# Two perceptrons with seven-product chunks: weight splits grouped five to a chunk, sums of the activations placed elsewhere

## The chip, the cores and the metric

The kernel runs on one core of one Trainium2 chip. The metric is the device time of one execution in microseconds (us). TensorE (PE) multiplies, VectorE (DVE) and ScalarE (ACT) work element by element, GpSimd (POOL) adds weight blocks here, and SyncE (SP) issues the weight loads. All five run their own instruction lists in order and meet only through semaphores.

## The reference, cut to what matters

The program is two transformer blocks of depth two each. The change touches only the two perceptrons of the second block, which is this function, applied to the normalised stream and added back with a gate:

```python
def squared_relu_mlp(h, w1, w2):
    return jnp.square(jax.nn.relu(h @ w1)) @ w2
...
x = x + g2 * squared_relu_mlp(modulate(rms_norm(x, norm_mlp[i]), sh2, sc2), mlp_w1[i], mlp_w2[i])
if not last:
    ...
    ctx = ctx + cg2 * squared_relu_mlp(modulate(rms_norm(ctx, norm_mlp[i]), csh2, csc2), mlp_w1[i], mlp_w2[i])
```

The stream `x` has 512 tokens of 1024 features, `ctx` has 256 tokens, the hidden layer has 4096 units, and everything is float32. The first perceptron (layer 0) serves both streams, 768 columns in all; the second (layer 1) serves `x` alone, 512 columns.

## The kernel before, in words

Float32 accuracy comes from splitting. Each operand is written as a high part (ACT copies it to the type that TensorE multiplies fast) and a low part (DVE subtracts the high part from the original), and each product is three matmuls: high by high, high by low, low by high.

The hidden layer is worked off in 16 chunks of 256 units, in class `Perceptron`. For each chunk there is an "up" (`h @ w1` for 256 units, squared relu) and a "down" (times `w2`, added to the stream). PE's order is up(0), then up(c), down(c-1) for c = 1 to 15, then down(15) (`tensor`). ACT (`scalar`) and DVE (`vector`) follow the same order, each with its own list.

Chunks 0 to 3 (`plain = 4`) are multiplied plainly. Chunks 4 to 15 use seven products of half-size blocks in place of eight: the weight tile of a chunk is cut in blocks a11, a12, a21, a22 of 512 columns (two halves of units by two halves of the features), and POOL forms four sums of them (`pool`, lines 2888 to 2894), the activations are cut likewise, and four sums of activation quarters are needed once per layer (`fold_steps`, ten additions on DVE, line 2875; `fold_high` on ACT, line 2902; `fold_low` on DVE, line 2906). The activations' sums must be there before up(4). The fourth of them is written over a quarter of the activations that only the plain chunks read, so its high part waits until the last plain up is multiplied (`self.used`).

Before up(c+2) the seven weight blocks are split: ACT runs `up_high` seven times (line 2936, 512 columns each) at the end of its down(c), and DVE runs `up_low` (line 2941), one after each of its first seven additions of down(c). In plain chunks there are two such splits of 1024 columns.

DVE's down(c) is the point that the text comes back to. PE produces the down result in eight blocks, o = 0 to 7. For each, DVE adds the block to the stream (line 3140; in layer 0 a second addition for `ctx_x`), after o = 1 it forms the low part of the other half of the next hidden activations (`rest`, line 3087), and after each addition it does one `up_low`. PE's block o may overwrite a PSUM bank only when an earlier addition is done: in layer 1 block o waits for the addition of block o-4, in layer 0 of block o-2 (`lag`, waits on `x_done`). So block 7 of layer 1 waits for addition 3, and block 5 of layer 0 waits for addition 3 too.

In DVE's up(c) of a seven-product chunk the order is: `down_low` for the first half of the down weights (line 2954), `combine` with product 2 (line 3118), `down_low` for the second half, `combine` with product 5, `square` of the first hidden half (line 3122), `combine` with product 6, `rest` of the first half, `combine` with product 7, `square` of the second half. Then ACT makes the second half's high part (line 3028) and goes on to `up_high`.

SP (`load`) issues the up weights of chunk c+2 only after the last `up_low` of chunk c+1, behind the down weights of chunk c. POOL starts its four sums of a chunk when that load has landed.

The buffers of the activations' sums (`spare`, `self.fold`) lie over columns 2048 to 3583 of the split weights `Uh` and `Ul`, in which blocks 4 to 6 of seven stand. So for chunk 4 the first `up_high` that writes there must wait for the last `fold_low` (`t_lo`, 4).

Of the kernel before, what the change touches and what calls it, by code (L numbers as in the profile page):

```python
# [22 lines left out]
ACT = mybir.ActivationFunctionType  # L23
ALU = mybir.AluOpType
# [16 lines left out]
CH2 = FF2 // 256  # L41
# [12 lines left out]
def program(nc, io):  # L54
# [11 lines left out]
    with top:  # L66
# [2696 lines left out]
        class Perceptron:  # L2763
# [5 lines left out]
            def __init__(self, ctx, S, xs, early, first_use_of_banks, gains, scratch, tail, give_early):  # L2769
# [4 lines left out]
                n, half = self.n, self.half  # L2774
# [7 lines left out]
                self.ah, self.al = sb(ctx, "a_hi", [128, 4, n], F32R), sb(ctx, "a_lo", [128, 4, n], F32R)  # L2782
                self.mid = scratch[:, 0:2 * n].rearrange("p (a n) -> p a n", a=2)
                self.sums = [scratch[:, 2 * n + 512 * k:2 * n + 512 * k + 512] for k in range(3)]
                at = 0
# [18 lines left out]
            def entry(self, e):  # L2804

                return 2 * (e - 1) if e <= self.plain else 2 * (self.plain - 1) + 7 * (e - self.plain)

# [52 lines left out]
            def fold_steps(self, dve, first, last):  # L2860

                q, (a, b) = (lambda part, k, m: self.quarter(part, k, m).bitcast(F32)), self.fold
                steps = ((a, q(0, 0, 1), q(0, 0, 0), ALU.subtract), (a, a, q(1, 0, 1), ALU.add),
                         (a, a, q(1, 0, 0), ALU.subtract), (b, q(0, 1, 1), a, ALU.subtract),
                         (b, b, q(1, 1, 1), ALU.add), (b, b, q(0, 1, 0), ALU.subtract),
                         (b, b, q(1, 1, 0), ALU.subtract), (a, q(0, 1, 1), q(0, 0, 1), ALU.subtract),
                         (a, a, q(1, 1, 1), ALU.add), (a, a, q(1, 0, 1), ALU.subtract))
                for n in range(first, last):
                    if n == 0:
                        dve.wait_ge(self.scaled[0], self.scaled[1])  # L2870
                    if n == 5:
                        dve.wait_ge(self.t_lo, 2)
                    if n:
                        dve.wait_ge(self.folded, n)
                    dve.tensor_tensor(*steps[n]).then_inc(self.folded, 1)  # L2875
# [19 lines left out]

            ADDED = {2: 2, 3: 3, 4: 4, 5: 1}

            def fold_high(self, act, t):
                act.wait_ge(self.folded, (3, 5, 10, 10)[t])
                if t == 3:  # L2900
                    act.wait_ge(self.used, 2 * self.plain)
                act.activation(self.combination(0, t), self.fold[t % 2], ACT.Copy).then_inc(self.t_hi, 1)
# [6 lines left out]
            def parts_of(self, e):  # L2909
                return 7 if self.plain <= e < CH2 else 2  # L2910

            def place(self, e, i):

                a = 512 * i if self.plain <= e < CH2 else 1024 * i
                return slice(a, a + (512 if self.plain <= e < CH2 else 1024))

            def up_high(self, act, e, i):
                if not self.plain <= e < CH2:
                    act.wait_ge(self.up_in[i], 16 * e)
                    if e == CH2:  # L2920
                        act.wait_ge(self.product, 7 * (e - 1 - self.plain) + 2 * i + 2)
                    elif e > 1:
                        act.wait_ge(self.used, 2 * (e - 1) + i + 1)
                    act.activation(self.Uh[:, self.place(e, i)], self.raw[:, i, :], ACT.Copy).then_inc(self.up_hi, 1)
                    return
                if i in self.ADDED:
                    act.wait_ge(self.added, 4 * (e - self.plain) + self.ADDED[i])
                else:
                    act.wait_ge(self.up_in[i // 6], 16 * e)
                if e > self.plain:  # L2930
                    act.wait_ge(self.product, 7 * (e - 1 - self.plain) + i + 1)
                elif i >= 4:
                    act.wait_ge(self.t_lo, 4)
                else:
                    act.wait_ge(self.used, 2 * self.plain)
                act.activation(self.Uh[:, self.place(e, i)], self.source(i), ACT.Copy).then_inc(self.up_hi, 1)  # L2936

            def up_low(self, dve, e, i):
                dve.wait_ge(self.up_hi, self.entry(e) + i + 1)
                src = self.source(i) if self.plain <= e < CH2 else self.raw[:, i, :]  # L2940
                dve.tensor_tensor(self.Ul[:, self.place(e, i)], src, self.Uh[:, self.place(e, i)].bitcast(F32),  # L2941
                                  ALU.subtract).then_inc(self.up_lo, 1)
# [14 lines left out]
            def tensor(self, pe, h_ready):  # L2957

                def up(c):
# [16 lines left out]
                    for i, bank in enumerate(self.BANKS):  # L2976
                        pe.wait_ge(self.up_lo, self.entry(c) + i + 1)
                        if i in (3, 4, 5):
# [44 lines left out]
            def scalar(self, act):  # L3023
# [6 lines left out]
                def up(c):  # L3030
                    if c < self.plain:
                        for j in range(2):
# [7 lines left out]
                            high(c, j)  # L3040
                            if c == 1:
                                self.fold_high(act, j)
                            if c == 3 and j == 0:
                                self.fold_high(act, 2)
                        return
# [16 lines left out]
                def down(c):  # L3062
# [7 lines left out]
                    for i in range(self.parts_of(c + 2)):  # L3070
                        if c + 2 == self.plain and i == 4:
                            self.fold_high(act, 3)
                        self.up_high(act, c + 2, i)
# [7 lines left out]
            def vector(self, dve):  # L3081
# [8 lines left out]
                def up(c):  # L3090
                    if c < self.plain:
                        for j in range(2):
                            if c == 1:
                                self.fold_steps(dve, (0, 3)[j], (3, 5)[j])
                            if c == 2 and j == 0:
                                self.fold_low(dve, 1)
                                self.fold_steps(dve, 5, 6)
                            if c == 3 and j == 0:
                                self.fold_steps(dve, 8, 10)
                            if c:  # L3100
# [3 lines left out]
                            if c == 0 or j == 0:  # L3104
                                rest(c, j)
                            if c == 2 and j == 0:
                                self.fold_steps(dve, 6, 7)
                        if c == 3:
                            self.fold_low(dve, 2)
                        return  # L3110
# [25 lines left out]
                def down(c):  # L3136
                    for o in range(8):
# [10 lines left out]
                        if c < CH2 - 1 and o < self.parts_of(c + 2):  # L3148
                            if c + 2 == self.plain and o == 4:
                                self.fold_low(dve, 3)  # L3150
                            self.up_low(dve, c + 2, o)
                        if c == 0 and o == 4:
                            self.fold_low(dve, 0)
                        if c == 1 and o == 4:
                            self.fold_steps(dve, 7, 8)

# [537 lines left out]
```

## Time and profile before

| what | us |
|---|---|
| median of three runs (3800.34 to 3805.57) | 3803.15 |
| the profiled execution | 3803.46 |
| its span in the profile | 3801.6 |
| PE busy | 3682.5 (97%) |
| DVE busy | 2586.5 (68%) |
| ACT busy | 1438.4 (38%) |
| POOL busy | 328.6 (9%) |

The granted clock of TensorE is 0.994 of full speed over the span (2.4 GHz is the upper level). Layer 0's perceptron lies at about 2470 to 2990 us of the span and layer 1's at about 3440 to 3795 us. A timeline line gives start, duration, engine and line, operation, written tile <- read tiles, shape and count; the bracket behind it is the idle time of the engine before it and what ended that. PEld is TensorE's weight load, which runs ahead of its matmul. Rows that start one after the other on an engine can overlap by some 0.07 us, because the next instruction starts while the last one drains.

### The profile page before, as it was taken

What the parts mean: (1) busy time and instruction counts of PE and PEld (TensorE: products, weight loads), DVE (VectorE), ACT (ScalarE), POOL (GpSimd) and SP (SyncE); (2) the same over time, 40 slices, a digit from 0 to 9 for tenths busy, and PEclk for the clock granted to TensorE, in tenths of its full rate; (3) what the DMA queues carried; (4) which work ended last, traced back from release to release, by engine and by line L of the source; (5) the groups of instructions that cost most, each with busy time, mean ns of one, the idle gap of its engine ahead of it and who ended that gap; (6) DMA issues with size and microseconds to landing.
All of it is one profiled execution on the core that took longest, in us unless ns stands there. A gap on an engine that the chain in (4) does not pass through costs nothing. (4 is left out here: it accounts for less than half of the span.)

```text
span 3801.6 us, 52485 instructions
## 1 busy us (share of the span) xinstructions
PE 3682.5 (97%) x19210; PEld 3102.1 (82%) x19210; DVE 2586.5 (68%) x4522; ACT 1438.4 (38%) x2574; POOL 328.6 (9%) x460
## 2 busy tenths in 40 slices
PE   8999999999999999999999999999999999999999
PEld 6888777888888877888877899888999868687887
DVE  6767674767766767567666378377777674647987
ACT  4223354222422234532224467333222454534432
POOL 0000021000000001200000011101112100001221
PEclk9999999999999999999999999999999999999999
DMA  6443312443444322134422121111112110002232
GB/s 249 134 132 100 111 34 96 145 132 119 145 134 133 115 71 74 67 121 136 133 75 77 49 58 44 38 68 56 67 67 70 65 47 1 28 29 83 95 107 82
DMA packets 96048, 341.38 MB, mean 90 GB/s; under 512 B 10815, under 2 KB 13247, under 8 KB 95068
## 3 DMA queue, kind: packets, MB, share of 16 engines
q1 hardware_dynamic: 73728, 264.96, 20.8%
q0 software_dynamic: 17152, 63.66, 5.2%
q10 hardware_dynamic: 4956, 9.90, 0.7%
q8 instruction: 138, 2.26, 0.2%
q14 instruction: 74, 0.61, 0.1%
HBM read 335.64 MB, written 7.39 MB: 90 GB/s over the span
## 5 line engine op out<-in xcount | busy, mean ns | idle before, releaser
L268 PE MATMUL ps<-h_hi,w_hi 128*128 128x512 f32 (+1 forms) x2194 | 861.0, 392 | 14.2 <-DVE w_lo L223 7.9
L269 PE MATMUL ps<-h_lo,w_hi 128*128 128x512 f32 (+1 forms) x2194 | 850.1, 387 | 0.0
L270 PE MATMUL ps<-h_hi,w_lo 128*128 128x512 f32 (+1 forms) x2194 | 849.8, 387 | 0.0
L223 DVE TENSOR_TENSOR w_lo<-w_first_raw,w_hi 128x1024 fp32r<-128x1024 f32 x243 | 297.2, 1224 | 311.7 <-ACT w_hi L208 311.5
L208 ACT ACTIVATE w_hi<-w_first_raw 128x1024 fp32r<-128x1024 f32 x241 | 254.8, 1058 | 652.1 <-PE ps L270 645.1
L268 PEld LDWEIGHTS ps<-h_hi,w_hi 128*128 128x128 f32 x2194 | 413.2, 188 | 107.0 <-DVE w_lo L223 12.5
L269 PEld LDWEIGHTS ps<-h_lo,w_hi 128*128 128x128 f32 x2194 | 413.4, 188 | 84.5 <-issue 3.4
L270 PEld LDWEIGHTS ps<-h_hi,w_lo 128*128 128x128 f32 x2194 | 413.0, 188 | 84.8
L268 PE MATMUL ps<-a_hi,w_hi 128*128 128x512 f32 x752 | 292.7, 389 | 6.7 <-DVE x L863 6.7
L269 PE MATMUL ps<-a_lo,w_hi 128*128 128x512 f32 x752 | 291.1, 387 | 0.0
L270 PE MATMUL ps<-a_hi,w_lo 128*128 128x512 f32 x752 | 291.0, 387 | 0.0
L268 PE MATMUL ps<-a_hi,w_early_hi 128*128 128x512 f32 x720 | 258.4, 359 | 11.8 <-DVE ctx_x L3140 7.3
L863 DVE SCALAR_TENSOR_TENSOR x<-ps,x 128x512 f32<-128x512 f32 x352 | 229.6, 686 | 40.4 <-PE ps L270 40.4
L269 PE MATMUL ps<-a_lo,w_early_hi 128*128 128x512 f32 x720 | 256.2, 356 | 0.0
L270 PE MATMUL ps<-a_hi,w_early_lo 128*128 128x512 f32 x720 | 255.2, 354 | 0.0
L208 ACT ACTIVATE w_hi<-w_raw 128x1024 fp32r<-128x1024 f32 x121 | 128.0, 1058 | 320.5 <-PE ps L270 317.9
L3140 DVE SCALAR_TENSOR_TENSOR x<-ps,mod,x 128x512 f32<-128x512 f32 x256 | 190.6, 748 | 47.6 <-PE ps L270 47.4
L223 DVE TENSOR_TENSOR w_lo<-w_raw,w_hi 128x1024 fp32r<-128x1024 f32 x121 | 148.0, 1223 | 109.0 <-ACT w_hi L208 109.0
L1109 ACT ACTIVATE arena<-arena,nm 128x768 f32<-128x768 f32 (+3 forms) x160 | 130.9, 818 | 171.6 <-DVE nm L1137 171.5
L758 ACT ACTIVATE a_hi<-val 128x512 fp32r<-128x512 f32 x88 | 55.6, 632 | 323.3 <-DVE val L833 323.3
L268 PEld LDWEIGHTS ps<-a_hi,w_hi 128*128 128x128 f32 x752 | 141.2, 188 | 41.6 <-DVE x L863 10.2
L268 PEld LDWEIGHTS ps<-a_hi,w_early_hi 128*128 128x128 f32 x720 | 136.0, 189 | 39.5 <-DVE x L3140 11.4
(369 smaller groups left out, 7154.8 us busy)
## 6 DMA issues: line engine op xcount, KB each, us to landing
w_first_raw<-in_w_first SPq DMA_DIRECT2D x213, 512.0 KB, 3.4
w_raw<-in_w_first SPq DMA_DIRECT2D x105, 512.0 KB, 3.4
shared<-in_w_ada POOLq DMA_DIRECT2D x96, 512.0 KB, 4.6
w_first_raw<-in_w_mlp SPq DMA_DIRECT2D x64, 512.0 KB, 3.5
w_raw<-in_w_mlp SPq DMA_DIRECT2D x64, 512.0 KB, 4.2
w_first_raw<-in_w_even SPq DMA_DIRECT2D x16, 512.0 KB, 3.5
near_stage<-in_near POOLq DMA_DIRECT2D x32, 256.0 KB, 2.9
w_first_raw<-in_w_odd SPq DMA_DIRECT2D x16, 512.0 KB, 3.5
```

The source lines that it names most:

```text
L208: act.activation(self.slot(n)[0], self.raw(n), ACT.Copy).then_inc(self.hi_done, 1)
L223: dve.tensor_tensor(lo, self.raw(n), hi.bitcast(F32), ALU.subtract).then_inc(self.lo_done, 1)
L268: pe.matmul(out, lhs[0], rhs[0], start=start, stop=False)
L269: pe.matmul(out, lhs[0], rhs[1], start=False, stop=False)
L270: return pe.matmul(out, lhs[1], rhs[0], start=False, stop=stop)
L758: act.activation(self.hi[0][:, 2 * (c % 2) + j, :], self.val[0][:, j, :], ACT.Copy).then_inc(self.hi_done, 1)
L863: m = dve.scalar_tensor_tensor(out=stream["x"][:, o, :], in0=ps[:, self.down_bank(8 * c + o, s), 0:stream["n"]], scalar=self.gains(s, o), ...
L1109: act.activation(self.row(u, 0, n), self.row(u, 0, n), ACT.Exp, bias=tmp["nm"][:, u % 16:u % 16 + 1], scale=-1.0, accum_out=tmp["sums"][:, ...
L3140: m = dve.scalar_tensor_tensor(out=x["x"][:, o, :], in0=ps[:, self.down_bank(8 * c + o, s), 0:x["n"]], scalar=self.gains(s, o), in1=x["x"] ...
```

## The change

It does two things. First, the ten additions for the activations' sums are ordered and placed otherwise: the third sum (t = 2) is now formed before the fourth (t = 3), and single steps stand behind additions 3 and 6 of down(0) and down(1), or behind `rest` in up(1) to up(3), where before five stood in up(1) and two in up(3). Second, the seven blocks of a chunk's weights are split in five parts, `PARTS`: a11 with a12 (1024 columns), a21+a22 (512), two of POOL's sums that lie next to each other (1024, `two_sums`), the third sum (512), a22 (512). ACT and DVE then run five splits where they ran seven, and DVE's five stand behind additions 0 to 4. For chunk 4 the third part already reaches the buffers of the activations' sums, so `fold_high(3)` and `fold_low(3)` stand before it instead of before the fifth of seven.

```diff
+                self.two_sums = scratch[:, 2 * n + 512:2 * n + 1536]
...
-                return 2 * (e - 1) if e <= self.plain else 2 * (self.plain - 1) + 7 * (e - self.plain)
+                return 2 * (e - 1) if e <= self.plain else 2 * (self.plain - 1) + 5 * (e - self.plain)
...
-                         (b, b, q(1, 1, 1), ALU.add), (b, b, q(0, 1, 0), ALU.subtract),
-                         (b, b, q(1, 1, 0), ALU.subtract), (a, q(0, 1, 1), q(0, 0, 1), ALU.subtract),
-                         (a, a, q(1, 1, 1), ALU.add), (a, a, q(1, 0, 1), ALU.subtract))
+                         (b, b, q(1, 1, 1), ALU.add), (a, q(0, 1, 1), q(0, 0, 1), ALU.subtract),
+                         (a, a, q(1, 1, 1), ALU.add), (a, a, q(1, 0, 1), ALU.subtract),
+                         (b, b, q(0, 1, 0), ALU.subtract), (b, b, q(1, 1, 0), ALU.subtract))
...
-                    if n == 5:
-                        dve.wait_ge(self.t_lo, 2)
+                    if n in (5, 8):
+                        dve.wait_ge(self.t_lo, 1 if n == 5 else 2)
...
-            ADDED = {2: 2, 3: 3, 4: 4, 5: 1}
+            PARTS = ((0, 2), (2, 3), (3, 5), (5, 6), (6, 7))
+            ADDED = {1: 2, 2: 4, 3: 1}
...
-                act.wait_ge(self.folded, (3, 5, 10, 10)[t])
+                act.wait_ge(self.folded, (3, 5, 8, 10)[t])
...
-                a = 512 * i if self.plain <= e < CH2 else 1024 * i
-                return slice(a, a + (512 if self.plain <= e < CH2 else 1024))
+                a, b = self.PARTS[i] if self.plain <= e < CH2 else (2 * i, 2 * i + 2)
+                return slice(512 * a, 512 * b)
+
+            def part(self, i):
+                return (self.raw[:, 0, :], self.source(2), self.two_sums, self.source(5), self.source(6))[i]
...
-                    act.wait_ge(self.product, 7 * (e - 1 - self.plain) + i + 1)
-                elif i >= 4:
+                    act.wait_ge(self.product, 7 * (e - 1 - self.plain) + self.PARTS[i][1])
+                elif i >= 2:
                     act.wait_ge(self.t_lo, 4)
...
-                act.activation(self.Uh[:, self.place(e, i)], self.source(i), ACT.Copy).then_inc(self.up_hi, 1)
+                act.activation(self.Uh[:, self.place(e, i)], self.part(i), ACT.Copy).then_inc(self.up_hi, 1)
...
-                        pe.wait_ge(self.up_lo, self.entry(c) + i + 1)
+                        pe.wait_ge(self.up_lo, self.entry(c) + (1, 1, 2, 3, 3, 4, 5)[i])
...
-                            if c == 1:
-                                self.fold_high(act, j)
-                            if c == 3 and j == 0:
-                                self.fold_high(act, 2)
+                            if (c, j) in ((1, 1), (2, 0), (3, 0)):
+                                self.fold_high(act, c - 1)
...
-                        if c + 2 == self.plain and i == 4:
+                        if c + 2 == self.plain and i == 2:
                             self.fold_high(act, 3)
...
-                            if c == 1:
-                                self.fold_steps(dve, (0, 3)[j], (3, 5)[j])
-                            if c == 2 and j == 0:
-                                self.fold_low(dve, 1)
-                                self.fold_steps(dve, 5, 6)
-                            if c == 3 and j == 0:
-                                self.fold_steps(dve, 8, 10)
+                            if j == 0 and c:
+                                self.fold_steps(dve, *((0, 2), (4, 6), (9, 10))[c - 1])
...
-                            if c == 2 and j == 0:
-                                self.fold_steps(dve, 6, 7)
-                        if c == 3:
-                            self.fold_low(dve, 2)
+                            if j == 0 and c in (1, 2):
+                                self.fold_steps(dve, *((2, 3), (6, 7))[c - 1])
+                            if j == 0 and c > 1:
+                                self.fold_low(dve, c - 1)
...
-                            if c + 2 == self.plain and o == 4:
+                            if c + 2 == self.plain and o == 2:
                                 self.fold_low(dve, 3)
...
-                        if c == 0 and o == 4:
+                        if c == 0 and o == 3:
+                            self.fold_steps(dve, 3, 4)
+                        if c == 0 and o == 6:
                             self.fold_low(dve, 0)
-                        if c == 1 and o == 4:
-                            self.fold_steps(dve, 7, 8)
+                        if c == 1 and o in (3, 6):
+                            self.fold_steps(dve, 7 + o // 6, 8 + o // 6)
```

## Rows read from the trace of the kernel before

**Rows 1.** Stretches with seven-product chunks: length, busy time of each engine, clock, DMA.

```profile
2640.00:2900.00 260.00, 260.00 (x1493) 242.90 (x1492) 184.84 (x273) 75.96 (x126) 51.86 (x34) 1.00 0.20 67
3560.00:3790.00 230.00, 228.18 (x1386) 201.43 (x1385) 203.20 (x266) 85.61 (x153) 53.75 (x36) 1.00 0.26 88
```

**Rows 2.** Timeline of PEld, layer 0: weight loads after a wait.

```profile
2516.88 0.19 PEld L268 LDWEIGHTS ps<-a_hi,w_early_hi 128*128 128x128 f32 x1 [2.29 <-DVE ctx_x L3140]
2520.00 0.19 PEld L268 LDWEIGHTS ps<-a_hi,w_early_hi 128*128 128x128 f32 x1 [0.97 <-issue]
...
2597.14 0.19 PEld L268 LDWEIGHTS ps<-a_hi,w_early_hi 128*128 128x128 f32 x1 [1.70 <-DVE ctx_x L3140]
...
2968.01 0.19 PEld L268 LDWEIGHTS ps<-a_hi,w_early_hi 128*128 128x128 f32 x1 [0.76 <-issue]
```

**Rows 3.** The same in layer 1: down(0), and one seven-product chunk.

```profile
3478.15 0.19 PEld L268 LDWEIGHTS ps<-a_hi,w_early_hi 128*128 128x128 f32 x1 [1.17 <-DVE x L3140]
...
3650.58 0.19 PEld L268 LDWEIGHTS ps<-a_hi,w_early_hi 128*128 128x128 f32 x1 [0.63 <-DVE x L3140]
```

**Rows 4.** Timeline of DVE, layer 0, plain chunks and the split of chunk 4.

```profile
2510.36 0.95 DVE L3103 TENSOR_TENSOR scratch<-scratch 128x768 f32<-128x768 f32 x1
...
2516.35 0.48 DVE L3140 SCALAR_TENSOR_TENSOR ctx_x<-ps,mod,ctx_x 128x256 f32<-128x256 f32 x1
...
2592.55 1.75 DVE L2906 TENSOR_TENSOR h_lo<-spare,h_hi 128x1536 fp32r<-128x1536 f32 x1
```

**Rows 5.** Timeline of ACT, layer 0: a relu, and splits of both sizes.

```profile
2507.27 0.87 ACT L3038 ACTIVATE scratch<-ps 128x512 f32<-128x512 f32 x2
...
2513.47 1.99 ACT L2924 ACTIVATE w_hi<-w_raw 128x1024 fp32r<-128x1024 f32 x2
...
2594.68 1.15 ACT L2936 ACTIVATE w_hi<-scratch 128x512 fp32r<-128x512 f32 x2 [8.26 <-DVE h_lo L2906]
```

**Rows 6.** Timeline of DVE, layer 0: down(3), then down(14) with its plain split.

```profile
2616.23 0.75 DVE L3140 SCALAR_TENSOR_TENSOR x<-ps,mod,x 128x512 f32<-128x512 f32 x1 [0.49 <-PE ps L270]
...
2618.33 0.75 DVE L3140 SCALAR_TENSOR_TENSOR x<-ps,mod,x 128x512 f32<-128x512 f32 x1 [0.36 <-PE ps L270]
...
2961.19 0.75 DVE L3140 SCALAR_TENSOR_TENSOR x<-ps,mod,x 128x512 f32<-128x512 f32 x1 [0.49 <-PE ps L270]
...
2962.56 1.23 DVE L2941 TENSOR_TENSOR w_lo<-w_raw,w_hi 128x1024 fp32r<-128x1024 f32 x1 [0.23 <-ACT w_hi L2924]
```

**Rows 7.** Timeline of DVE, layer 1: one chunk between the first and the last.

```profile
3552.97 0.42 DVE L3118 TENSOR_TENSOR scratch<-ps,scratch 128x256 f32<-128x256 f32 x1 [0.36 <-PE ps L2993]
...
3637.72 1.22 DVE L2954 TENSOR_TENSOR w_early_lo<-w_first_raw,w_early_hi 128x1024 fp32r<-128x1024 f32 x1 [1.05 <-ACT w_early_hi L2950]
3639.30 0.42 DVE L3118 TENSOR_TENSOR scratch<-ps,scratch 128x256 f32<-128x256 f32 x1 [0.36 <-PE ps L2993]
3639.76 1.50 DVE L3122 SCALAR_TENSOR_TENSOR scratch<-scratch 128x512 f32<-128x512 f32 x1
...
3646.01 0.74 DVE L3140 SCALAR_TENSOR_TENSOR x<-ps,mod,x 128x512 f32<-128x512 f32 x1
3647.31 0.69 DVE L2941 TENSOR_TENSOR w_lo<-w_raw,w_hi 128x512 fp32r<-128x512 f32 x1 [0.56 <-ACT w_hi L2936]
...
3649.78 0.75 DVE L3140 SCALAR_TENSOR_TENSOR x<-ps,mod,x 128x512 f32<-128x512 f32 x1
...
3768.48 0.42 DVE L3118 TENSOR_TENSOR scratch<-ps,scratch 128x256 f32<-128x256 f32 x1 [0.36 <-PE ps L2993]
```

**Rows 8.** Timeline of POOL, layer 1, the first two of four sums.

```profile
3639.42 1.29 POOL L2888 TENSOR_TENSOR scratch<-w_raw 128x512 f32<-128x512 f32 x1 [15.51 <-DMA w_raw<-in_w_mlp]
3640.79 1.62 POOL L2890 TENSOR_TENSOR w_raw<-w_raw 128x512 f32<-128x512 f32 x1
```

**Rows 9.** Timeline of SP, layer 1: the load that those sums wait for.

```profile
3634.56 0.81 SPq L2841 DMA_DIRECT2D w_raw<-in_w_mlp  x2
```

**Rows 10.** Timeline of DVE, layer 1, down(14): a plain split of 1024 columns.

```profile
3774.19 1.23 DVE L2941 TENSOR_TENSOR w_lo<-w_raw,w_hi 128x1024 fp32r<-128x1024 f32 x1 [0.76 <-ACT w_hi L2924]
```

More of the change, by code:

```diff
@@ L2909, in parts_of @@
             def parts_of(self, e):
-                return 7 if self.plain <= e < CH2 else 2
+                return 5 if self.plain <= e < CH2 else 2
             def place(self, e, i):
-                a = 512 * i if self.plain <= e < CH2 else 1024 * i
-                return slice(a, a + (512 if self.plain <= e < CH2 else 1024))
+                a, b = self.PARTS[i] if self.plain <= e < CH2 else (2 * i, 2 * i + 2)
+                return slice(512 * a, 512 * b)
+            def part(self, i):
+                return (self.raw[:, 0, :], self.source(2), self.two_sums, self.source(5), self.source(6))[i]
             def up_high(self, act, e, i):
@@ L2928, in up_high @@
                 else:
-                    act.wait_ge(self.up_in[i // 6], 16 * e)
+                    act.wait_ge(self.up_in[i // 4], 16 * e)
                 if e > self.plain:
-                    act.wait_ge(self.product, 7 * (e - 1 - self.plain) + i + 1)
-                elif i >= 4:
+                    act.wait_ge(self.product, 7 * (e - 1 - self.plain) + self.PARTS[i][1])
+                elif i >= 2:
                     act.wait_ge(self.t_lo, 4)
@@ L2935, in up_high @@
                     act.wait_ge(self.used, 2 * self.plain)
-                act.activation(self.Uh[:, self.place(e, i)], self.source(i), ACT.Copy).then_inc(self.up_hi, 1)
+                act.activation(self.Uh[:, self.place(e, i)], self.part(i), ACT.Copy).then_inc(self.up_hi, 1)
             def up_low(self, dve, e, i):
                 dve.wait_ge(self.up_hi, self.entry(e) + i + 1)
-                src = self.source(i) if self.plain <= e < CH2 else self.raw[:, i, :]
+                src = self.part(i) if self.plain <= e < CH2 else self.raw[:, i, :]
                 dve.tensor_tensor(self.Ul[:, self.place(e, i)], src, self.Uh[:, self.place(e, i)].bitcast(F32),
```

## The prediction

> **What bounds the kernel now.** I read first the busy times by stretch, then the waits of PE, then the timelines of DVE, ACT, POOL and SP around each wait. With seven-product chunks PE is busy for all 260.00 us of a stretch of layer 0 and for 228.18 of 230 us in layer 1 [rows 1]. So nothing is won where PE does not wait, and what an edit is worth is read from PE's few waits on DVE in the downs. In layer 0 these are in the plain chunks, where weight loads stood 2.29 and 0.97 us in down(0) and 1.70 us in down(2) [rows 2]; the steady chunks have none. In layer 1, down(0) has a wait of 1.17 us [rows 3], and the steady chunks each lose some 0.6 us, mostly ahead of block 6 [rows 3]: from 3552.97 to 3768.48 are ten periods of 21.55 us [rows 7]. One chunk with no wait is some 21.0 (21.6 less 0.6), and I take the first one, up(4) to up(5), at that.
>
> Two rules come from rows. In layer 1 the load of block o+4 starts 0.80 us after DVE starts addition o (3649.78 to 3650.58, [rows 3, 7]). In layer 0 it starts 0.53 us after the `ctx_x` addition begins (2516.35 to 2516.88, [rows 2, 4]). PE needs 2.10 us for a block of layer 0 (2616.23 to 2618.33, [rows 6]) and, estimated from the same 48 matmuls at 512 columns, 1.36 us in layer 1.
>
> **Grouping, layer 0, steady.** Five splits in place of seven issue two fewer instructions on ACT and on DVE per chunk. A split of 512 holds DVE 0.60 us (0.69 less the overlap of 0.08, [rows 7]), one of 1024 holds it 1.14 (1.23 less that, [rows 10]), so a merge saves 0.06 us; on ACT the second of two 1024 splits takes 0.95 (1.99 less 1.04) against two of 0.53 [rows 5], so 0.1. The order matters more. Up to addition 3, DVE used to do three blocks of splits; now parts 0 to 2 are five blocks. down(14) of before already does what a first part of 1024 does: addition 0 at 2961.19, the split at 2962.56 after waiting 0.23 us for ACT, which is 1.37 later [rows 6], and PE's load waits 0.76 there [rows 2]. From addition 0 then: split 1.37 to 2.51, addition 1 with `ctx_x` 1.06 to 3.57, `rest` 0.87 to 4.44, part 1 0.60 to 5.04, addition 2: its `ctx_x` starts at 5.70 and releases block 4 at 6.23. PE wants block 4 at 5.98 (three blocks of 2.10 less an estimated 0.32 from a block's end to its addition). That is 0.25 us of new wait. In down(14) the same reckoning puts PE at 2961.19+5.98 = 2967.17 and its load at 2968.01, a wait of 0.84, of which the row shows 0.76 as idle. Part 2 of 1024 then puts the `ctx_x` of addition 3 at 7.90 and block 5 at 8.43, where PE is ready at 8.33: 0.10 more. Parts 3 and 4 are early enough. So 0.35 us for each of down(3) to down(13), eleven chunks: **+3.9 us**. The bounds are 0 (releases 0.3 earlier than worked out) and the 0.84 of down(14), where both parts are of 1024: 0 to 9 us.
>
> **Grouping, layer 1, steady.** Let C be the start of the `combine` that product 5 releases (3639.30). Before, addition 0 starts at C+6.71 (3646.01) and the next C is at +21.60. Addition 0 is late because POOL's four sums begin at C+0.12 [rows 8], and a DVE instruction with both inputs in SBUF stands until POOL's current one is done: `square` takes 1.50 us instead of 0.69 [rows 7]; POOL's next one ends 1.15 after DVE's (3642.41 against 3641.26).
> (a) Behind addition 0: the first split began 1.30 after it (3647.31) with ACT's 512 form; ACT's 1024 form takes 0.43 longer, so 1.73. Then addition 1 starts at 1.73+1.14 = 2.87, addition 2 at 2.87+0.66+0.60 (`rest`)+0.60 = 4.73, addition 3 at 4.73+0.66+1.14 = 6.53, and the last split ends at 9.14, since only four additions with their splits stand ahead of it, not six. Block 7 waits for addition 3 and starts at 6.53+0.80 = 7.33. From there to the next C were 8.95 us before (block 6 at 3650.58, block 7 1.36 later, next C at 3639.30+21.60 = 3660.90). So C follows addition 0 by 16.28, against 14.89 before: 1.39 us more.
> (b) Ahead of it: SP issues the up load when the last split ends, and POOL starts 4.86 after that (3634.56 to 3639.42, [rows 8, 9]). That is 9.14+4.86 = 14.00 after addition 0, so POOL's sums now begin 2.28 us before C. The queue then goes: `down_low` of the second half, due at C-1.58 [rows 7], stands until POOL's first sum ends at C-0.99 and ends at +0.08; POOL's second ends at 1.23; `square` ends at 1.78; third sum 2.93; `combine` 3.22; fourth sum 4.37; `rest` 4.92; the last `combine` reads PSUM and waits for nothing; the second `square` meets no sum; addition 0 starts at C+5.90, not C+6.71. Four collisions remain, but the first falls on an instruction with time to spare.
> The period is 5.90+16.28 = 22.18. Eleven of them are 244.0 us, against 21.0+215.5 = 236.5: **+7.5 us**. It closes on itself: once block 7 waits, POOL's start before the next C is fixed by the load alone, and a load 0.3 us faster or slower moves the period by as much. Bounds: 21.0 if PE waits for nothing (-5.5 us) and 23.0 if addition 0 stays at C+6.71 (+16).
>
> **The activations' sums, layer 0.** A step of 1536 holds DVE some 1.75 us (as 2592.55, [rows 4]). In up(1) five stood ahead of the second hidden half; three stand there now. The relu of that half ended at 2508.14 [rows 5] and DVE took it at 2510.36 [rows 4]; now DVE waits for it, 2.2 us sooner. ACT's first `up_high` follows by as much, at 2511.25 instead of 2513.47 [rows 5], DVE's split starts at 2512.33, addition 1 at 2513.47, and its `ctx_x` at 2514.13 releases block 3 at 2514.66 (before 2516.88); `rest` 0.87, the split 1.14 and addition 2 release block 4 at 2517.73 (before 2520.00, [rows 2]). PE gains 2.27 us. Steps 3 and 4 and the first low part then lie behind additions 3 to 7 of down(0) and ahead of up(2)'s first hidden half, which PE makes ready 8 us later; the moved steps of up(2), down(1) and up(3) end likewise before PE has the next half, and POOL's first sums, which they meet in down(1), have 10 us to spare. If that cover were gone, a step would cost its 1.75. In down(2) the cover is gone: the last low part (1.75 us) stood behind addition 4 and made block 7 wait (2597.14, [rows 2]); now it stands behind addition 2, ACT's third part waits for it (as at 2594.68, [rows 5]), and takes 1.04, then DVE's 1.14, and only then comes addition 3, which releases block 5. In the time of before: low part 2588.66 to 2590.41, ACT to 2591.49, split to 2592.67, block 5 at 2593.86, so down(2) ends at 2593.86+6.30 = 2600.16 against 2599.24: 0.92 lost, up to 1.2 with the 0.38 us that ACT took at 2594.68. **-1.3 us** in all, with bounds of -4 (no wait in down(2)) and +0.5.
>
> **The same, layer 1.** down(0): block 6 started at 3478.15 [rows 3]; two steps of 1024 fewer ahead of it (1.23 each, as [rows 10]) put it at 3475.66: -2.5. down(2) had no wait; now low part, ACT and split stand in a row ahead of addition 3 (1.2+1.1+1.1), and block 7 starts 1.8 us late. **-0.7**, bounds -3 and +1.
>
> **Sum.** +3.9 +7.5 -1.3 -0.7 = +9.4 on the profiled execution's 3803.46 (0.3 above the median of 3803.15): 3812.9, and against the median **3812.5**.
>
> The Trainium skill speaks here in two places. "VectorE: DVE Perf Modes", section on the TRN2 errata, says that VectorE and ScalarE pay a fixed cost per instruction with SBUF sources, 58 and 224 cycles, so that fewer and larger tiles win. By that a merge would save an estimated 0.06 us on DVE, as the rows have it, and 0.19 on ACT, where they show 0.1; ACT's first part would still end 0.43 later, and the sum would stay.
>
> "SBUF — State Buffer", section "Who interferes with whom", says: "Issue order, not op shape, decides who blocks." The rows have both orders. By that rule sums that start sooner could be the ones that stand, which is the second rival's hope; in the queue worked out above DVE still arrives second four times.
>
> **Rivals.** *Only the moved steps count*: the later additions still reach PE in time, as seven splits did in layer 0, and the merges bring 0.12 us per chunk of layer 1 at most. For it: PE waits nowhere in layer 0's 260 us [rows 1]. Against: down(14)'s wait. Time: 3803.2-2.0-1.3 = 3799.9; between this and the forecast lie part cases.
> *Faster: POOL's sums leave the way.* One place, layer 1 ahead of addition 0: begun earlier, they fall into DVE's idle 1.05 us before `down_low` [rows 7]. It decides where addition 0 starts before C+4.7; then block 7 finds addition 3 done (4.7+7.33 is when PE gets there), the period is 21.0, and 11 of them give -5.5. For it: the sums begin 2.4 us sooner. Against: they last 5.5 us and would have to begin 3.5 us before C. Time: 3803.2-5.5-2.0 = 3795.7 without layer 0's waits, 3799.6 with them.
> *Worse*: addition 0 stays at C+6.71. Time: 3812.5+8.9 = 3821.4; against it stands the closed queue in (b).
>
> **Chances.** Forecast 0.6 (3807 to 3818), first rival 0.2, second 0.15, third 0.05. The range, 3798 to 3819, takes in part of both faster cases. About 0.2%, 7.6 us, is what a measurement of this kernel can tell from no change. Two thirds of the forecast's share and part of the third rival lie above 3810.8: 0.45 slower. Half of the second rival lies below 3795.5: 0.08 faster. 0.47 remain within.
>
> **What would show it.** In the profile after: layer 1's period 22.2, POOL's first sum 2.3 us before C, addition 0 at C+5.9, and waits ahead of blocks 5, 6 and 7; layer 0's steady chunks with waits ahead of blocks 4 and 5; down(0) 2.3 us shorter; down(2) with a wait ahead of block 5 near 3 us. The prediction is wrong if layer 1's periods stay under 21.6 or layer 0 shows no new wait.

## The result, and the profile after

The changed kernel takes **3813.86 us** (median of 9 runs, 3805.25 to 3817.44) against 3803.55 for the kernel before (9 runs beside them): ratio 1.0023, 95% interval 1.0012 to 1.0034. The forecast was 3812.5. The profiled execution took 3814.49 us with a span of 3812.7 us.

Three marks cut each span: PE's last wait ahead of layer 0's perceptron, the last `ctx_x` addition of that perceptron, and the first weight load of layer 1's perceptron. First the kernel before, then the kernel after:

```profile
2488.00 0.19 PEld L268 LDWEIGHTS ps<-h_hi,w_early_hi 128*128 128x128 f32 x1 [1.57 <-DVE h_lo L565]
...
2994.17 0.48 DVE L3140 SCALAR_TENSOR_TENSOR ctx_x<-ps,mod,ctx_x 128x256 f32<-128x256 f32 x1
...
3441.92 0.19 PEld L268 LDWEIGHTS ps<-h_hi,w_early_hi 128*128 128x128 f32 x1 [0.76 <-issue]
```

```profile
2489.37 0.19 PEld L268 LDWEIGHTS ps<-h_hi,w_early_hi 128*128 128x128 f32 x1 [1.59 <-DVE h_lo L565]
...
2998.17 0.48 DVE L3139 SCALAR_TENSOR_TENSOR ctx_x<-ps,mod,ctx_x 128x256 f32<-128x256 f32 x1
...
3445.92 0.19 PEld L268 LDWEIGHTS ps<-h_hi,w_early_hi 128*128 128x128 f32 x1 [0.75 <-issue]
```

Layer 0's perceptron went from 506.17 to 508.80 us (+2.63), the stretch between the two perceptrons stayed at 447.75, and layer 1's perceptron with the short end of the program went from 359.68 to 366.78 (+7.10). The remaining 1.37 us lie ahead of layer 0's perceptron, where nothing was edited. This cut serves for the experiments too, since it leaves out what varies elsewhere.

Layer 1's stretch [rows 1] by engine (length, busy time and count of PE, PEld, DVE, ACT, POOL, then clock, DMA share, GB/s):

```profile
3560.00:3790.00 230.00, 226.25 (x1358) 195.16 (x1357) 195.34 (x241) 83.74 (x134) 59.56 (x38) 1.00 0.26 88
```

DVE is less busy than before (195.34 against 203.20) and issues fewer instructions (241 against 266). PE nevertheless does less in these 230 us (1358 matmuls shown against 1386), since each chunk takes longer; its busy time, 1.93 us lower, shows little of that. PE's waits, layer 0 first (down(0), down(2), one steady chunk), then layer 1 (down(0), down(2), one steady chunk), for [rows 2, 3]:

```profile
2516.06 0.19 PEld L268 LDWEIGHTS ps<-a_hi,w_early_hi 128*128 128x128 f32 x1 [1.44 <-DVE ctx_x L3139]
2519.18 0.19 PEld L268 LDWEIGHTS ps<-a_hi,w_early_hi 128*128 128x128 f32 x1 [0.96 <-issue]
...
2587.86 0.19 PEld L268 LDWEIGHTS ps<-a_hi,w_early_hi 128*128 128x128 f32 x1 [0.42 <-issue]
2592.93 0.19 PEld L268 LDWEIGHTS ps<-a_hi,w_early_hi 128*128 128x128 f32 x1 [2.92 <-DVE ctx_x L3139]
...
2622.47 0.19 PEld L268 LDWEIGHTS ps<-a_hi,w_early_hi 128*128 128x128 f32 x1 [0.23 <-issue]
...
3479.63 0.19 PEld L268 LDWEIGHTS ps<-a_hi,w_early_hi 128*128 128x128 f32 x1 [0.85 <-DVE x L3139]
...
3526.40 0.19 PEld L268 LDWEIGHTS ps<-a_hi,w_early_hi 128*128 128x128 f32 x1 [1.98 <-DVE x L3139]
...
3677.95 0.19 PEld L268 LDWEIGHTS ps<-a_hi,w_early_hi 128*128 128x128 f32 x1 [0.33 <-DVE x L3139]
3679.81 0.19 PEld L268 LDWEIGHTS ps<-a_hi,w_early_hi 128*128 128x128 f32 x1 [0.64 <-DVE x L3139]
3681.61 0.19 PEld L268 LDWEIGHTS ps<-a_hi,w_early_hi 128*128 128x128 f32 x1 [0.58 <-DVE x L3139]
```

One chunk of layer 1 on DVE, for [rows 7], and POOL's sums in it, for [rows 8]:

```profile
3644.68 1.67 DVE L2960 TENSOR_TENSOR w_early_lo<-w_first_raw,w_early_hi 128x1024 fp32r<-128x1024 f32 x1 [1.26 <-ACT w_early_hi L2956]
3646.27 0.42 DVE L3117 TENSOR_TENSOR scratch<-ps,scratch 128x256 f32<-128x256 f32 x1
3646.73 1.32 DVE L3121 SCALAR_TENSOR_TENSOR scratch<-scratch 128x512 f32<-128x512 f32 x1
...
3652.16 0.74 DVE L3139 SCALAR_TENSOR_TENSOR x<-ps,mod,x 128x512 f32<-128x512 f32 x1
3653.89 1.23 DVE L2947 TENSOR_TENSOR w_lo<-w_raw,w_hi 128x1024 fp32r<-128x1024 f32 x1 [0.99 <-ACT w_hi L2942]
...
3658.69 0.75 DVE L3139 SCALAR_TENSOR_TENSOR x<-ps,mod,x 128x512 f32<-128x512 f32 x1
...
3666.86 1.61 DVE L2960 TENSOR_TENSOR w_early_lo<-w_first_raw,w_early_hi 128x1024 fp32r<-128x1024 f32 x1 [1.26 <-ACT w_early_hi L2956]
3668.45 0.42 DVE L3117 TENSOR_TENSOR scratch<-ps,scratch 128x256 f32<-128x256 f32 x1
```

```profile
3643.97 1.29 POOL L2889 TENSOR_TENSOR scratch<-w_raw 128x512 f32<-128x512 f32 x1 [15.52 <-DMA w_raw<-in_w_mlp]
3645.34 2.15 POOL L2891 TENSOR_TENSOR w_raw<-w_raw 128x512 f32<-128x512 f32 x1
```

C (the `combine` with product 5) lies at 3646.27 and 3668.45. POOL's first sum begins 2.30 us before C, addition 0 comes at C+5.89, the first split 1.73 and addition 3 6.53 us after addition 0, and the next C 16.29 after it. C at 3668.45 has no bracket: it follows directly on a `down_low` that lasted 1.61 instead of 1.22 us. That matters below.

### The profile page after: what moved, and what is told of

It is laid out like the page before. It is cut to its first block and busy times, and to the rows that moved or that the text cites. A ratio compares the mean times of both kernels' runs of the same rounds, so it can differ in the third digit from the quotient of the medians.

```text
span 3812.7 us, 52343 instructions
## 1 busy us (share of the span) xinstructions
PE 3692.3 (97%) x19210; PEld 3102.1 (81%) x19210; DVE 2578.5 (68%) x4474; ACT 1434.3 (38%) x2526; POOL 331.6 (9%) x460
## 5 line engine op out<-in xcount | busy, mean ns | idle before, releaser
L3054 ACT ACTIVATE scratch<-ps 128x384 f32<-128x384 f32 (+1 forms) x96 | 42.1, 438 | 362.7 <-PE ps L2999 361.4
```

Of the source, the lines that this page charges most:

```text
L3054: act.activation(mid[:, j, a:a + half], ps[:, bank, 0:half], ACT.Copy).then_inc(self.kept, 1)
```

## The experiments

All were timed against the kernel before on the same chip (its medians there: 3802.94, 3803.66 and 3803.72). The stages of the profiled executions, cut as above:

| kernel | median us | 95% interval of the ratio to before | layer 0 | between | layer 1 |
|---|---|---|---|---|---|
| before | 3803.55 | 1 | 506.17 | 447.75 | 359.68 |
| after | 3813.86 | 1.0012 to 1.0034 | 508.80 | 447.75 | 366.78 |
| folds_only | 3797.41 | 0.9969 to 0.9995 | 502.92 | 447.67 | 358.41 |
| groups_only | 3821.64 | 1.0030 to 1.0064 | 512.60 | 447.84 | 371.44 |
| sums_at_5 | 3840.86 | 1.0086 to 1.0124 | 530.13 | 447.63 | 375.24 |
| sums_at_5_layer1 | 3822.51 | 1.0023 to 1.0053 | 508.75 | 447.78 | 374.83 |
| after_no_sums | 3798.51 | 0.9979 to 0.9996 | 508.83 | 444.40 | 353.38 |
| narrow_first | 3790.61 | 0.9948 to 0.9974 | 501.63 | 447.88 | 351.99 |
| narrow_no_sums | 3790.91 | 0.9954 to 0.9975 | 501.93 | 447.75 | 351.56 |
| wide_once_first | 3808.04 | 0.9999 to 1.0017 | 505.12 | 448.54 | 364.16 |
| seven_early | 3792.40 | 0.9951 to 0.9975 | 503.19 | 450.08 | 353.33 |
| late_load | 3795.04 | 0.9966 to 0.9989 | 501.98 | 447.67 | 355.97 |

Where an expectation below gives layer 0 some 950 us, it counts the stretch between as well. "Steady chunks" are the seven-product chunks between the first and the last; their period is the time from one C to the next.

**The two halves of the change.** *folds_only* is the kernel before with the new order and places of `fold_steps`, `fold_high` and `fold_low`; *groups_only* is the kernel after with the old ones. Of folds_only against before (the other lines of the change that touch `fold_steps`, `fold_high` and `fold_low` go with them; groups_only takes the same lines back):

```diff
-                            if c == 1:
-                                self.fold_steps(dve, (0, 3)[j], (3, 5)[j])
...
+                            if j == 0 and c:
+                                self.fold_steps(dve, *((0, 2), (4, 6), (9, 10))[c - 1])
```

> The kernel before with only the activations' sums moved; seven splits stay. My theory (the moved steps win in down(0) of both layers, the grouping loses): layer 0 gains 2.3 us in down(0) and 0.7 in down(2), because the third low part no longer stands ahead of addition 0; layer 1 gains 2.5 in down(0); nothing else moves: 3803.5 - 5.5 = 3798.0 us. Rival (the moved steps cost, because they now lie in the downs): 3803.5 or more.

> The changed kernel with the activations' sums put back where they stood; five splits stay. My theory: 0.35 to 0.4 us for each of 11 chunks in layer 0 (+4), 0.6 for each in layer 1 (+7), and down(2) longer by 1.9 (layer 0) and 3.2 (layer 1), because the last low part, ACT's wide part and DVE's wide part stand in a row ahead of addition 3: 3803.5 + 16 = 3819.5 us. Rival (grouping saves instructions and the moved steps are what costs): below 3803.5.

Layer 0 gave -3.25 and +6.43, layer 1 -1.27 and +11.76. So the moved sums gain and the grouping loses, as the prediction had it. In folds_only layer 1 gained 1.2 us less than expected: the period went from 21.55 to 21.65 (C from 3543.93 to 3760.42 in ten); why was not traced. The halves together make +13.7, the change as a whole +9.7, so they do not simply add. In down(2) of layer 1 groups_only waits 0.41 and 2.98 us where the kernel after waits 1.98, which is 1.4 of these 4; the rest was not traced.

**POOL's place.** *sums_at_5* holds POOL's sums in the kernel after until product 5 of the chunk before:

```diff
                         pool.wait_ge(self.up_lo, self.entry(c))
+                        pool.wait_ge(self.product, 7 * (c - 1 - self.plain) + 5)
```

> The changed kernel, with POOL's four sums held back until product 5 of the chunk before, where they began before the change. My theory (the earlier sums took 0.8 us off the way to addition 0, and the wide parts cost 1.4 behind it): addition 0 goes back to C+6.7, the period of layer 1 from 22.15 to 23.0, some 10 chunks: 3814 + 8.5 = 3822.5 us; layer 0 is as it was, since DVE does not bind there. Rival (the earlier sums are what costs, by colliding with the low part of the down weights): faster than 3814, near 3808.

Layer 1 did as expected: period 22.94, +8.46. The total missed by 18 us, and the place is layer 0 (+21.33), where I had not looked at POOL's rows: in the kernel before the sums begin there well ahead of C (2604.13 against a C of 2610.04 in the first chunk) and are over at its `square`. Held to product 5, they met it. In sums_at_5:

```profile
2637.50 0.56 DVE L3118 TENSOR_TENSOR scratch<-ps,scratch 128x384 f32<-128x384 f32 x1 [1.53 <-PE ps L3000]
2638.09 1.57 DVE L3122 SCALAR_TENSOR_TENSOR scratch<-scratch 128x768 f32<-128x768 f32 x1
...
2641.16 2.04 DVE L3092 TENSOR_TENSOR a_lo<-scratch,a_hi 128x768 fp32r<-128x768 f32 x1
```

Uncontended, these two take 0.96 us each. *sums_at_5_layer1* holds them in layer 1 alone:

```diff
+                        if self.n == 512:
+                            pool.wait_ge(self.product, 7 * (c - 1 - self.plain) + 5)
```

> The kernel after, with POOL's four sums of a chunk held back until product 5 of the chunk before, in layer 1 alone; layer 0 is left as in the kernel after (holding them there as well made its chunks collide anew). My theory: the earlier start of POOL's sums, 2.3 us before the combine with product 5 (C), is what puts addition 0 at C+5.89 and not C+6.7. Held back it must return to C+6.68 and the period must go from 22.15 to 22.94, as in the run that held both layers; layer 0's stage stays at 956.5 us. Total 3813.9+8.5 = 3822.4 (3820 to 3825). Rival: POOL's place moves nothing on the path and the excess over before comes from the wide parts alone: no change, 3814.

3822.51, with layer 0 at 508.75 and layer 1 +8.05: addition 0 back at C+6.67, period 22.94.

```profile
3650.45 0.42 DVE L3119 TENSOR_TENSOR scratch<-ps,scratch 128x256 f32<-128x256 f32 x1 [0.36 <-PE ps L3001]
...
3657.12 0.74 DVE L3141 SCALAR_TENSOR_TENSOR x<-ps,mod,x 128x512 f32<-128x512 f32 x1
```

So the early start of the sums is worth 0.78 us of addition 0's place per chunk, the term (b) of the prediction. *after_no_sums* asks the opposite and takes POOL's work away (the same on all four sums):

```diff
-                    pool.tensor_tensor(self.sums[0], a11, a21, ALU.subtract).then_inc(self.added, 1)
+                    w = slice(0, 16 if self.n == 512 and c > self.plain else 512)
+                    pool.tensor_tensor(self.sums[0][:, w], a11[:, w], a21[:, w], ALU.subtract).then_inc(self.added, 1)
```

> The kernel after, with POOL's four sums of chunks 5 to 15 of layer 1 cut to their first 16 of 512 columns (the rest of the sums is left out); everything else is as it was. The question is whether the wide parts alone make PE wait in layer 1, or only together with POOL's sums. My theory: without the collisions addition 0 starts at about C+4.0 (C is the start of the combine with product 5), block 7 is released at C+4.0+7.33 = C+11.3, and PE gets there only at C+11.8: no wait, period 21.04, layer 1's stage 366.8-11*1.14 = 354.3 us, total 3813.9-12.5 = 3801.4 (3799 to 3803). Layer 0 keeps its 0.4 us per chunk. Rival: the wide parts ahead of addition 3 are enough for a wait, and the period stays near 22.15: 3814. Second rival: POOL's place brings half: 3806 to 3809.

3798.51, half a microsecond below the range given; layer 1's stage is 353.38 (expected 354.3). Its steady chunks show no wait, and the period is 20.98 (C from 3612.88 to 3633.86):

```profile
3633.86 0.42 DVE L3118 TENSOR_TENSOR scratch<-ps,scratch 128x256 f32<-128x256 f32 x1 [0.36 <-PE ps L3000]
3634.32 0.69 DVE L3122 SCALAR_TENSOR_TENSOR scratch<-scratch 128x512 f32<-128x512 f32 x1
...
3638.05 0.75 DVE L3140 SCALAR_TENSOR_TENSOR x<-ps,mod,x 128x512 f32<-128x512 f32 x1
```

Addition 0 comes at C+4.19, and the prediction's second rival had said that PE waits for nothing below C+4.7. In layer 1's steady chunks the wide parts alone cost nothing; they cost together with POOL's collisions.

**The order of the parts.** *narrow_first* keeps the five parts and does the three of 512 ahead of the two of 1024 (chunk 4 apart, where the parts that may be written early come first); waits and places follow:

```diff
+            def order(self, e):
+                return (1, 0, 3, 4, 2) if e == self.plain else (1, 3, 4, 0, 2)
...
-                a, b = self.PARTS[i] if self.plain <= e < CH2 else (2 * i, 2 * i + 2)
+                a, b = self.PARTS[self.order(e)[i]] if self.plain <= e < CH2 else (2 * i, 2 * i + 2)
```

> The changed kernel with its five parts in another order: the three of 512 columns first, behind additions 0 to 2, the two of 1024 behind additions 3 and 4. For chunk 4 the order is a21+a22, a11 with a12, and the last three, with the last low part behind addition 3, the three splits behind additions 4 to 6. My theory (what costs is the wide splits ahead of the additions that PE waits for, not the number of parts or their total): layer 0's steady chunks back to 31.27, layer 1's addition 0 at C+6.0 and no wait, so a period of 21.0; down(0) gains 2.3 and 2.5 and down(2) of layer 0 some 2: 3803.5 - 12.3 = 3791 us. Rival (five parts cost by the earlier sums or by their total): 3810 or more.

3790.61: no wait is left in the steady chunks of either layer, and the kernel is faster than those before and after the change. Layer 0's chunks take 31.36 us, as in the kernel before (the 31.27 expected was too low), and layer 1's 21.03, with C waiting for PE again:

```profile
3631.64 0.42 DVE L3121 TENSOR_TENSOR scratch<-ps,scratch 128x256 f32<-128x256 f32 x1 [0.36 <-PE ps L3003]
...
3652.68 0.42 DVE L3121 TENSOR_TENSOR scratch<-ps,scratch 128x256 f32<-128x256 f32 x1 [0.36 <-PE ps L3003]
```

*narrow_no_sums* is its control, with POOL's sums cut as above:

> The same cut of POOL's sums, in the five parts with the three narrow ones first. There the steady chunks of layer 1 have no wait of PE left. My theory: POOL's collisions are hidden behind PE, period 21.04 and total 3790.6, as with the whole sums (3789 to 3792). Rival: POOL and DVE still hold PE up somewhere that the waits don't show: 3785 or less.

3790.91, the same: here PE hides POOL. *wide_once_first*, against narrow_first:

```diff
-                return (1, 0, 3, 4, 2) if e == self.plain else (1, 3, 4, 0, 2)
+                return (1, 0, 3, 4, 2) if e == self.plain else (0, 1, 3, 4, 2)
```

> Five parts again, for chunks 5 to 15 in the order a11 with a12 (1024), a21+a22 (512), the third sum (512), a22 (512), the two neighbouring sums (1024): one wide part first, the other last. It prices the first wide part by itself. By the reckoning of the prediction: in layer 1 the first split begins 1.73 us after addition 0, addition 2 at 4.73, addition 3 at 5.99 (6.53 in the kernel after), block 7 starts at 6.89, the next C at 6.89+8.95 = 15.84; POOL's sums begin about 2 us before C and addition 0 at C+6.0: period 21.84. In layer 0 block 4 still waits 0.25 us and block 5 no more: +0.27 per chunk. Total 3790.6+11*(0.80+0.27) = 3802.4 (3799 to 3805). Rival: only the second wide part, which stands ahead of addition 3, makes PE wait, and the first is covered: 3791 to 3793. Other rival: the first wide part alone costs all of it: 3812 to 3814.

It missed by 5.6 us, of which 3.4 lie in layer 1's stage (+12.17 on narrow_first, expected +8.8). The places behind addition 0 (3665.31) were as worked out: split +1.73, addition 2 +4.73, addition 3 +5.99. But the next C came at +16.26, not +15.84:

```profile
3665.31 0.74 DVE L3143 SCALAR_TENSOR_TENSOR x<-ps,mod,x 128x512 f32<-128x512 f32 x1
...
3671.30 0.74 DVE L3143 SCALAR_TENSOR_TENSOR x<-ps,mod,x 128x512 f32<-128x512 f32 x1
...
3679.59 2.06 DVE L2964 TENSOR_TENSOR w_early_lo<-w_first_raw,w_early_hi 128x1024 fp32r<-128x1024 f32 x1 [1.26 <-ACT w_early_hi L2960]
3681.57 0.41 DVE L3121 TENSOR_TENSOR scratch<-ps,scratch 128x256 f32<-128x256 f32 x1
```

C no longer waits for PE but for `down_low`, which stands behind POOL's first sum (3679.28). That sum follows the up load, and the load the last split, which ends 9.14 us after addition 0, exactly as in the kernel after. So there is a second loop: last split, load, POOL's first sum, `down_low`, C, addition 0. Taking block 7's wait away leaves that loop. The first one can be seen alone in sums_at_5_layer1, where POOL is held and C waits for PE: there C follows addition 0 by 22.94-6.67 = 16.27 us. The two have the same length.

**Number or place.** *seven_early* is folds_only, with its seven splits of 512 and nothing merged, but in chunks 5 to 15 two of them stand behind each of additions 3 and 4:

```diff
+                            for i in ((0,), (1,), (2,), (3, 4), (5, 6), (), (), ())[o]:
+                                self.up_low(dve, c + 2, i)
```

> The kernel before with the activations' sums in their new places and seven splits of 512 as before, but for chunks 5 to 15 the splits stand one behind additions 0 to 2 and two behind additions 3 and 4 (before: one behind each of 0 to 6). Nothing is merged. My theory: place in the queue is what counts, not the number of splits. The last split then ends some 8.7 us after addition 0, not 10.15, so the up load and with it POOL's sums come 1.4 us sooner, addition 0 comes at about C+6.1 and no block waits: layer 1's period 21.0 to 21.1, layer 1's stage near 352 us, layer 0 as in the run with the sums' new places alone (950.6). Total 3791.5 (3790 to 3793.5). Rival: the two fewer instructions of the grouping are needed for that gain; then it stays near the run with the sums' new places alone, 3797.4.

3792.40, a ratio of 0.9963 against 0.9961 for narrow_first, with the same periods (31.36 in layer 0, 21.03 in layer 1 up to the last two): in the steady chunks the two fewer instructions are worth nothing that can be measured. (Its layer 0 is 1.56 us longer than narrow_first's, mostly ahead of the first seven-product chunk, where chunk 4's splits also stand otherwise.) The Trainium skill, "VectorE: DVE Perf Modes", section on the TRN2 errata, holds that a large tile pays the fixed cost once and many small ones pay it each. Here a merge spared DVE, an engine with room, some 0.06 us, and the change lost 0.35 us per chunk of layer 0 and 0.65 of layer 1 with a large tile in front.

*late_load* is narrow_first with SP's up load held until addition 6:

```diff
+                    if self.plain < e <= CH2:
+                        sp.wait_ge(self.x_done, 8 * (e - 3) + 7)
```

> The five parts with the three narrow ones first, and SP's load of a chunk's up weights held until addition 6 of the down before it is done, for chunks 5 to 15 (it was issued when the last split ends, 1.3 us sooner). My theory: what the narrow-first order wins in layer 1 over the old seven splits comes from the earlier load, which lets POOL's sums begin 1.3 us before C. Held back, the load is issued 10.1 us after addition 0 as in the kernel before, POOL begins at about C+0.1, addition 0 comes at C+6.7, block 6 waits again for some 0.6 us and the period goes from 21.04 to 21.55 or 21.85: total 3790.6+5.6 to +9 = 3796 to 3800, with 3797 as the value. Layer 0 stays, since POOL has 9 us to spare there. Rival: the gain comes from fewer instructions on DVE behind addition 0, and the time of the load doesn't matter: 3790.6.

3795.04, between rival and expectation. In most chunks POOL begins at about C+0.1, a wait of some 0.64 us is back ahead of block 6 and the period is 21.5; some periods stay at 21.0 (C 3564.76 to 3585.83, and 3693.55 to 3714.53). Layer 1 lost 3.98 us, not 5.6, out of the 6.42 that narrow_first had won there over folds_only. So the earlier load is shown to carry most of that gain; the size expected was 1.4 times the one measured.

## Why the prediction was right, step by step

- **Layer 1, steady: +7.5 predicted, +8.0 measured.** Ten periods go from 3557.59 to 3779.57, 22.20 each (predicted 22.18). (a) From addition 0 to C: 16.29 (16.28). (b) POOL 2.30 before C (2.28), addition 0 at C+5.89 (5.90). The half microsecond more comes from the first of the eleven periods, taken at 21.0 for the kernel before: it took 20.68 there and 22.23 now. (A chunk without a wait does take 21.0: 20.98 in narrow_no_sums. But a chunk of the kernel before lost more than the 0.6 us read: beside the 0.63 of [rows 3] it waits 0.24 ahead of block 5, at 3648.72.) The numbers held, but the account was incomplete. I put the 16.28 down to block 7 alone and let `down_low` end 0.08 us behind C as if that were slack. wide_once_first shows that `down_low` behind POOL's first sum closes the loop as well (16.26 us), and after_no_sums that the wide parts without POOL cost nothing there. That both loops have the same length was luck: had the second been longer, the period would have missed by as much.
- **Layer 0, steady: +0.35 per chunk predicted, 0.35 measured on average.** From down(3) to down(14) addition 0 went from 2616.23 to 2961.19 before, eleven periods of 31.36 us; now from 2616.18 to 2964.95, 31.71. The terms behind it came as worked out: split +1.37, `ctx_x` of addition 2 at +5.69 (5.70), block 4 at +6.29 (6.23). One wait shows per chunk, ahead of block 4; the one ahead of block 5, forecast at 0.10, does not show. Ten of the eleven periods are 0.30 to 0.36 longer, with the wait of block 4 alone, and one, 32.01, is 0.65 longer: there the first split came 1.72 us after addition 0, not 1.37. So block 4 was put a little low, block 5 too high, and the exact average is partly luck.
- **Transitions.** Layer 0's down(0) waits 1.44 and 0.96 us where it waited 2.29 and 0.97 [rows 2], with addition 1 and 2 early as predicted (block 3 worked out at 2514.66, block 4 at 2517.73; seen at 2516.06 and 2519.18 in an execution that is 1.37 us later). These waits fell by 0.9 us only; the rest of the 2.2 us gained is a wait ahead of block 2 that is gone and that the prediction did not list, as it did not list the first of two in layer 1's down(0). In the kernel before:

```profile
2512.42 0.19 PEld L268 LDWEIGHTS ps<-a_hi,w_early_hi 128*128 128x128 f32 x1 [1.26 <-DVE ctx_x L3140]
...
3475.75 0.19 PEld L268 LDWEIGHTS ps<-a_hi,w_early_hi 128*128 128x128 f32 x1 [2.34 <-DVE x L3140]
```

The sum did not suffer, since it was worked out from releases and not from waits. Layer 0's down(2) waits 2.92 ahead of block 5 ("near 3") and 0.42 ahead of block 4, the latter not named. Layer 1: block 6 of down(0) starts at 3479.63, in a layer that begins 4.00 us later, so at 3475.63 in the time of before (3475.66); down(2) waits 1.98 (1.8). The layers as a whole: +2.63 (+2.6) and +7.10 (+6.8); with the seven-product chunks taken off, layer 0's transitions are 2.63-11*0.35 = -1.2 (-1.3) and layer 1's 7.10-8.02 = -0.9 (-0.7).
- **Rivals.** That only the moved steps count fell with the waits of layer 0. That POOL's sums leave the way failed on its own condition: they began earlier, but addition 0 only got to C+5.89 and would have needed C+4.7. Without the sums it gets there, and the gain follows. By the Trainium skill's "SBUF — State Buffer", section "Who interferes with whom", the order of issue decides who stands. The traces agree: in the kernel after POOL issues first (3643.97 against 3644.68) and `down_low` takes 1.67 us; in narrow_first DVE issues first and POOL's sum takes 2.12:

```profile
3630.06 1.23 DVE L2964 TENSOR_TENSOR w_early_lo<-w_first_raw,w_early_hi 128x1024 fp32r<-128x1024 f32 x1 [1.20 <-ACT w_early_hi L2960]
...
3637.75 0.74 DVE L3143 SCALAR_TENSOR_TENSOR x<-ps,mod,x 128x512 f32<-128x512 f32 x1
```

```profile
3630.31 2.12 POOL L2889 TENSOR_TENSOR scratch<-w_raw 128x512 f32<-128x512 f32 x1 [14.07 <-DMA w_raw<-in_w_mlp]
```

The size of (b) in layer 1 is shown by a run; so are the effect of the parts' order and that the merge as such brings nothing measurable in the steady chunks. That each transition has the cause named was read from rows and not varied on its own.

## What to carry to other kernels

In an in-order queue what counts is what stands ahead of the instruction that another engine waits for: put the short pieces there, the long ones behind it, and merge only where nothing waits (order alone: 1.0023 against 0.9961). Where an engine shares access with another, follow the loop through the load that starts it: here DVE's own last split, by way of SP's load, set when POOL came into DVE's way. And look at that engine's place in every stage before moving it: the same added wait cost 8 us in one layer and 21 in the other.

## What the runs showed of the hardware

- **One late load can shift the chunks after it.** In seven_early periods are 21.03 until an up load whose issue took 2.09 us instead of 0.80 (why is open). POOL then began behind C (3719.59 against 3719.36), PE waited 0.36 and 0.64 us in that chunk and 0.26 and 0.64 in the next, the last that POOL's sums fall into, and the two periods were 21.72 and 21.64.

```profile
3692.26 0.80 SPq L2841 DMA_DIRECT2D w_raw<-in_w_mlp  x2
...
3713.30 2.09 SPq L2841 DMA_DIRECT2D w_raw<-in_w_mlp  x2
```

- **The stretch between the perceptrons** took 447.6 to 447.9 us in nine of the twelve executions of the table, 448.54 in wide_once_first's, 450.08 in seven_early's and 444.40 in after_no_sums', though nobody edited it. The lengths go with TensorE's granted clock over this stretch: 0.99 of the upper level (2.4 GHz) in the nine, 0.98 in the two longer ones, 1.00 in the shortest. In seven_early's it is 0.98 from 3100 to 3200 us and 0.95 from 3200 to 3300, in the kernel after 1.00 and 0.97. No run varied it. A time of the whole kernel carries that; the times of the two layers do not.
- **The additions that read PSUM were not held up**: in the chunk of the kernel after, the `combine` with product 5 took 0.42 us while POOL's second sum (2.15 us) ran, the `square` behind it, with both inputs in SBUF, 1.32 instead of 0.69.
